# Where a tile's first norm is applied, how dense work is placed behind norms, and staggered down-projection pairs in a fused encoder layer on eight cores

**Trace summary.** The page is one execution under the profiler, slowest core; times in us unless marked ns, Lnnn a source line. Parts: engine busy times, 40 slices in busy tenths (PEclk is TensorE's granted clock), DMA queues, the critical chain, the costliest instruction groups (busy, mean ns, idle before and its releaser), DMA issues.

```text
span 4089.9 us, 66723 instructions; the slowest of 8 cores (4042.7 to 4089.9 us)
## 1 busy us (share of the span) xinstructions
PE 3352.1 (82%) x24299; PEld 2127.7 (52%) x24532; DVE 1677.6 (41%) x3408; ACT 1253.1 (31%) x2367; POOL 299.4 (7%) x384
## 2 busy tenths in 40 slices
PE   5758778898899889986989798979998887767774
PEld 2434554546454655465555555555656445544454
DVE  2124543364345443444454434543454334432124
ACT  1023133222434234423322233224332453232211
POOL 1110001100000000000000000000000000033300
PEclk9879989998999999997999899989998998888898
DMA  9997669954434444343545343534344324599966
GB/s 154 222 173 173 166 150 194 208 165 143 131 125 133 150 140 129 120 153 117 169 134 191 102 141 125 195 104 132 127 145 144 116 98 140 190 176 175 150 160 222
DMA packets 332964, 621.71 MB, mean 152 GB/s; under 512 B 86820, under 2 KB 206628, under 8 KB 325992
## 3 DMA queue, kind: packets, MB, share of 16 engines
q1 hardware_dynamic: 154936, 519.62, 38.3%
q0 software_dynamic: 177712, 97.82, 19.8%
HBM read 625.76 MB, written 89.39 MB: 175 GB/s over the span
## 4 chain that ended last, share of the span: by engine, by line
PE 66%; DMA 13%; DVE 11%; issue 5%; ACT 4%; POOL 1%; DVEq 0%; SPq 0%; ACTq 0%; POOLq 0%
PE ps L545 25%; PE ps L559 14%; PE ps L608 10%; PE ps L596 5%; PE ps L750 3%; DMA sb_ring<-w_gu 2%; PE ps L733 2%; DMA sb_ring<-w_dn 2%; PE ps L524 2%; DVE sb_r L1147 1%; DVE sb_r L1124 1%; DVE sb_st L1129 1%; ACT sb_xn L918 1%; DMA sb_ring<-scr_gu 1%; DMA sb_xn<-xp 1%
## 5 line engine op out<-in xcount | busy, mean ns | idle before, releaser
L545 PE MATMUL ps<-sb_xb,sb_ring 128*128 128x512 bf16 (+1 forms) x6150 | 1332.4, 370 | 113.0 <-DMA sb_ring<-w_gu 29.0
L545 PEld LDWEIGHTS ps<-sb_xb,sb_ring 128*128 128x128 bf16 x6336 | 590.8, 100 | 739.2 <-issue 170.9
L559 PE MATMUL ps<-sb_ring,sb_hT 128*128 128x256 bf16 x5808 | 706.3, 280 | 115.3 <-DVE sb_r L1124 70.4
L559 PEld LDWEIGHTS ps<-sb_ring,sb_hT 128*128 128x128 bf16 x5808 | 570.1, 100 | 216.2 <-issue 134.5
L1161 DVE SCALAR_TENSOR_TENSOR sb_sg<-sb_sg,ps 128x512 f32<-128x512 f32 (+1 forms) x396 | 253.3, 642 | 695.0 <-ACT sb_sg L934 694.9
L1098 ACT ACTIVATE sb_P<-ps,sb_alibi 128x128 bf16<-128x128 f32 (+3 forms) x912 | 385.9, 494 | 323.2 <-PE ps L733 323.1
L934 ACT ACTIVATE sb_sg<-ps 128x512 f32<-128x512 f32 (+1 forms) x396 | 222.4, 563 | 825.1 <-PE ps L545 756.5
L1124 DVE SCALAR_TENSOR_TENSOR sb_r<-ps,sb_r 128x512 f32<-128x512 f32 (+1 forms) x272 | 176.2, 671 | 550.6 <-PE ps L559 371.6
L1166 DVE TENSOR_TENSOR sb_hT<-ps,sb_sg 128x512 bf16<-128x512 f32 (+1 forms) x396 | 253.1, 645 | 297.7 <-PE ps L545 295.7
L608 PE MATMUL ps<-sb_ring,sb_mr 128*128 128x256 bf16 x2368 | 281.8, 283 | 20.6 <-DMA sb_ring<-w_v 16.1
L524 PE MATMUL ps<-sb_identb,sb_xn 128*128 128x128 bf16 x1056 | 100.2, 252 | 224.6 <-ACT sb_xn L918 201.5
(11 more groups left out here) (171 smaller groups left out, 2404.4 us busy)
## 6 DMA issues: line engine op xcount, KB each, us to landing
sb_ring<-scr_gu SPq DMA_DIRECT2D x352, 512.0 KB, 3.7
sb_ring<-scr_dn SPq DMA_DIRECT2D x176, 512.0 KB, 4.0
sb_ring<-scr_win SPq DMA_DIRECT2D x80, 512.0 KB, 4.4
sb_gb<-lng SPq DMA_DIRECT2D x36, 1024.0 KB, 7.3
sb_ring<-w_gu POOLq DMA_DIRECT2D x44, 512.0 KB, 16.5
scr_gu<-sb_ring SPq DMA_DIRECT2D x44, 512.0 KB, 7.9
sb_r<-xp SPq DMA_DIRECT2D x32, 512.0 KB, 8.3
y_p<-sb_r SPq DMA_DIRECT2D x32, 512.0 KB, 2.9
```

Source lines behind the costliest of these rows:

```text
L545: op = e.matmul(ps[:, 0:T], lhsT=s[:, c:c + 128], rhs=src[:, kc, 0:T], start=kc == 0, stop=kc == KC - 1)
L559: op = e.matmul(acc[b // 2][:, b % 2 * 256:b % 2 * 256 + 256], lhsT=hT[:, fc, b * 128:(b + 1) * 128], rhs=s[:, lin % 8 * 256:lin % 8 * 256 ...
```

**Old kernel.**

| | before |
|---|---|
| time, median of 3 (lowest to highest) | 4090.5 us (4085.0 to 4573.1) |
| profiled execution: its own time / span of its slowest core | 4091.5 / 4089.9 us |
| spans of the 8 cores | 4042.7 to 4089.9 us |
| granted TensorE clock of the slowest core (1 is full speed) | 0.931 |
| TensorE matmul busy | 3352.1 us (82%) |
| VectorE / ScalarE / GpSimd busy | 1677.6 / 1253.1 / 299.4 us |
| HBM traffic over the span | 175 GB/s |
| shares of the chain that ended last | PE 66%, DMA 13%, DVE 11%, issue 5%, ACT 4% |

**Computes.**

```python
# D_MODEL 1024, D_FF 2816, 4 heads, N_MEM 256, DEPTH 1; alpha = 2 ** 0.25
def swiglu_half(x, w_gu, w_down):
    gate, up = jnp.split(x @ w_gu, 2, axis=-1)
    return 0.5 * ((jax.nn.silu(gate) * up) @ w_down)

def trunk_layer(x, k_past, v_past, mem_k, mem_v, layer_idx, p):
    x = post_norm(x, swiglu_half(x, p['ffn1_w_gu'], p['ffn1_w_down']), p['ln1_g'], p['ln1_b'])
    z = x @ p['w_in']                      # q, k, v, gmlp u, gmlp v
    ...                                    # differential attention and spatial gating
    mix = jnp.concatenate([a, g_out], axis=-1) @ p['w_out']
    x = post_norm(x, mix, p['ln2_g'], p['ln2_b'])
    x = post_norm(x, cross_attention(x, mem_k, mem_v, p['cross_wq'], p['cross_wo']), p['ln3_g'], p['ln3_b'])
    x = post_norm(x, swiglu_half(x, p['ffn2_w_gu'], p['ffn2_w_down']), p['ln4_g'], p['ln4_b'])
    return x, k, v, v_rows

def post_norm(x, h, g, b):
    return layer_norm(ALPHA * x + h, g, b)
```

**Patch.**

- Norm 0 of a tile: its statistics close the phase before, as they did, but `lnb` and `lnc` now stand among the first gate and up units of the next phase, at set places in microseconds of dense work (1.75 to 20.5). The middle starts behind the last `lnc` of norm 0.
- Norm 2 is transposed at the end of its own phase, no longer at the start of the next.
- A unit of the middle now has a share, which is scaled, and a `follow`, a number of microseconds of dense work that stands behind it unscaled. Norms 1 and 2, the cross attention and the last head's closing have `follow`; attention, projections and gating have shares.
- A down projection runs its second pair of blocks one unit (four matmul steps) behind the first, and has 23 units, not 22. VectorE adds each pair to the residual at the unit where it ends, and takes the statistics of each pair then.
- Tile 1's casts to feature-major are moved into the opening phase, and prompt loads are issued later in a phase.
- The bias matmul of the gating reads 128 rows (95 of them zero), not 33.

```diff
 def dense_units(p):
...
-    def norm(gi, t, tail):
-        out = [(("lna", gi, t), 4.0)] + [(("lnb", gi, t, b), 2.4) for b in range(blocks(t))]
-        if tail:
-            out += [(("lnc", gi, t, b), 0.7) for b in range(blocks(t) + 1)]
-        return out
-
-    if 0 <= before <= SMP:
-        units += [(("lnc", 2, before, b), 0.7) for b in range(blocks(before) + 1)]
-        units += gu(2, before)
...
+    if before >= 0:
+        units += gu(2, before) + dn_and_xT(2, before, after if after <= SMP else None)
...
-        units += [(("xf", after), 0.01)] + dn(1, after)
-        units += norm(0, after, True)
+        units += [(("xf", after), 0.01)] + dn_and_xT(1, after, after + 1 if p < 0 else None) + [(("lna", 0, after), 0.01)]
     else:
         units += last
+    if 0 <= p <= SMP:
+        own = [(("lnb", 0, p, b), 1.75 + 3.5 * b) for b in range(blocks(p))] + [(("lnc", 0, p, b), 6.5 + 3.5 * b) for b in range(blocks(p) + 1)]
+        out, done = [], 0.0
+        own.sort(key=lambda u: u[1])
+        for u in units:
+            while own and own[0][1] <= done:
+                out.append((own.pop(0)[0], 0.5))
+            out.append(u)
+            done += u[1]
+        units = out + [(u, 0.5) for u, _ in own]
     return units
...
 def mid_units(t):
     units = []
+    def add(unit, share=0.0, follow=0.0):
+        units.append((unit, follow, share))
+
+    def norm(gi):
+        add(("lna", gi, t), follow=9.0 if t < SMP else 5.0)
+        for b in range(blocks(t)):
+            add(("lnb", gi, t, b), follow=3.0 if t < SMP else 4.0)
+            if b > 0:
+                add(("lnc", gi, t, b - 1), follow=0.8)
+        add(("lnc", gi, t, blocks(t) - 1), follow=1.6)
+        add(("lnc", gi, t, blocks(t)), follow=1.6)
...
-        units += [(("at", t, len(steps)), 1.0), (("af", t, 3), 5.0), (("ag", t, 3), 2.0), (("afT", t, 3), 2.0)]
-    units += [(("out", "wout", t, j), 0.0) for j in range(4)]
-    units += [(("lna", 1, t), 6.0)] + [(("lnb", 1, t, b), 2.2) for b in range(blocks(t))]
-    units += [(("lnc", 1, t, b), 0.8) for b in range(blocks(t) + 1)]
-    units += [(("qc", t, j), 0.3) for j in range(4)]
+        add(("at", t, len(steps)), follow=1.0)
+        add(("af", t, 3), follow=5.5)
+        add(("ag", t, 3), follow=2.5)
+        add(("afT", t, 3), follow=1.5)
+    for j in range(4):
+        add(("out", "wout", t, j))
+    norm(1)
+    for j in range(4):
+        add(("qc", t, j), 0.3)
...
         for hh in range(5):
-            units += [(("cx", t, hh), 2.4)]
+            add(("cx", t, hh), follow=3.4)
             if hh > 0:
-                units += [(("cT", t, hh - 1), 0.8)]
-    units += [(("out", "wo", t, j), 0.0) for j in range(4)]
-    units += [(("lna", 2, t), 0.0)] + [(("lnb", 2, t, b), 0.0) for b in range(blocks(t))]
+                add(("cT", t, hh - 1), follow=1.2)
+    for j in range(4):
+        add(("out", "wo", t, j))
+    norm(2)
     return units
...
 def schedule():
...
-        total, given = sum(w for _, w in mid), sum(d for _, d in dense)
+        if mid:
+            start = [u for u, _ in dense].index(("lnc", 0, p, blocks(p))) + 1
+            order += [("dense", p, u) for u, _ in dense[:start]]
+            dense = dense[start:]
+        follow, shares = sum(f for _, f, _ in mid), sum(s for _, _, s in mid)
+        scale = max(sum(d for _, d in dense) - follow, 0.0) / max(shares, 1.0)
         due, done = 0.0, 0.0
-        dense = list(dense)
-        for u, w in mid:
+        for u, f, s in mid:
             order.append(("mid", p, u))
-            due += w * given / total
+            due += f + s * scale
...
                     elif kind == "dn":
                         _, f, t, u = unit
-                        for lin in range(4 * u, 4 * u + 4):
...
+                        for n in range(4):
+                            for pr in range(pairs(t)):
+                                lin = 4 * (u - pr) + n
+                                if 0 <= lin < 4 * NFC:
+                                    down(unit, f, t, lin, pr)
...
+            def down(unit, f, t, lin, pr):
+                q, fc = lin // NFC, lin % NFC
+                if lin % 8 == 0 and pr == 0:
+                    slot[("dn", lin // 8 % 2)] = weights("dn%d" % f, lin // 8)
+                s, i = slot[("dn", lin // 8 % 2)]
+                if fc == 0:
+                    acc[pr] = take(dbank, ("dn", f, t, q, pr), [("xr", f, t, q, pr)])
+                pe.wait_ge("mul", f, t, fc)
+                for b in pblk(t, pr):
+                    op = e.matmul(acc[pr][:, b % 2 * 256:b % 2 * 256 + 256], lhsT=hT[:, fc, b * 128:(b + 1) * 128],
...
+                if lin % 8 == 7 and pr == pairs(t) - 1:
+                    names.append(done_with(unit, i))
...
-                            op = e.matmul(ps[:, g * 128:(g + 1) * 128], lhsT=onesB[0:33, :], rhs=bsb[wi][0:33, g * 128:(g + 1) * 128], start=False, stop=True)
+                            op = e.matmul(ps[:, g * 128:(g + 1) * 128], lhsT=onesB[:, :], rhs=bsb[wi][:, g * 128:(g + 1) * 128], start=False, stop=True)
...
-                    for b in range(blocks(t)):
-                        dve.wait_ge("xr", *key, pairs(t) - 1)
+                    dve.wait_ge("xr", *key, pr)
+                    for b in blks:
                         op = e.bn_stats(out=st6[f][:, b, q // 2, :], in_=x[:, b, (q - 1) * 256:(q + 1) * 256])
```

More of the change, by code:

```diff
@@ L112, in width, with pairs @@
     return 128 * blocks(t)
+def pairs(t):
+    return 2 if t < SMP else 1
 def attn_steps(t):
@@ L129, in dn, with dn_and_xT @@
     def dn(f, t):
-        return [(("dn", f, t, i), 0.55 if t == SMP else 1.75) for i in range(22)]
-    def norm(gi, t, tail):
-        out = [(("lna", gi, t), 4.0)] + [(("lnb", gi, t, b), 2.4) for b in range(blocks(t))]
-        if tail:
-            out += [(("lnc", gi, t, b), 0.7) for b in range(blocks(t) + 1)]
-        return out
-    if 0 <= before <= SMP:
-        units += [(("lnc", 2, before, b), 0.7) for b in range(blocks(before) + 1)]
-        units += gu(2, before)
[L141 to L149, removed]
+        return [(("dn", f, t, i), 0.55 if t == SMP else 1.75) for i in range(dn_units(t))]
+    def dn_and_xT(f, t, new):
+        d = dn(f, t)
+        if new is None:
+            return d
+        out = []
+        for b in range(blocks(new)):
+            out += d[5 * b:5 * b + 5] + [(("xT", new, b), 0.7)]
+        return out + d[5 * blocks(new):]
+    if before >= 0:
+        units += gu(2, before) + dn_and_xT(2, before, after if after <= SMP else None)
+    if p < 0:
         units += [(("xT", after, b), 0.7) for b in range(blocks(after))]
-    last = [(u, 0.01) for u, _ in norm(3, before, False)] if 0 <= before <= SMP else []
+    last = [(("lna", 3, before), 0.01)] + [(("lnb", 3, before, b), 0.01) for b in range(blocks(before))] if 0 <= before <= SMP else []
     if after <= SMP:
@@ L165, in mid_units, with dn_units @@
+    return units
+def dn_units(t):
+    return 21 + pairs(t)
 def mid_units(t):
     units = []
+    def add(unit, share=0.0, follow=0.0):
[8 more added lines that the diff above has]
+        add(("lnc", gi, t, blocks(t)), follow=1.6)
@@ L167, in mid_units @@
     if t < SMP and t % NQ == 0:
-        units += [(("mx", t, b), 0.3) for b in range(2)]
+        for b in range(2):
+            add(("mx", t, b), 0.3)
         for j in range(4):
-            units += [(("mk", t, j), 0.0)] + ([(("mkT", t, j - 1), 0.0)] if j > 0 else [])
+            add(("mk", t, j))
+            if j > 0:
+                add(("mkT", t, j - 1))
         for j in range(4):
-            units += [(("mv", t, j), 0.0)] + ([(("mkT", t, 3), 0.0)] if j == 0 else [])
-    units += [(("wq_", t, j), 0.3) for j in range(2)] + [(("wk_", t, j), 0.3) for j in range(2)]
@@ L174, in mid_units @@
-    units += [(("wv_", t, 0), 0.3), (("kT", t, 0), 0.3), (("wv_", t, 1), 0.3), (("kT", t, 1), 0.3)]
-    units += [(("wu_", t, j), 0.0) for j in range(2)] + [(("wg_", t, j), 0.0) for j in range(2)]
+            add(("mv", t, j))
+            if j == 0:
+                add(("mkT", t, 3))
+    for j in range(2):
+        add(("wq_", t, j), 0.3)
+    for j in range(2):
+        add(("wk_", t, j), 0.3)
+    for j in range(2):
+        add(("wv_", t, j), 0.3)
+        add(("kT", t, j), 0.3)
+    for k in ("wu_", "wg_"):
+        for j in range(2):
+            add((k, t, j))
@@ L176, in mid_units @@
     if t == SMP:
-        units += [(("ga", t), 4.0), (("gb", t, 0), 2.0), (("mix", t, 0), 1.0), (("qbd", t), 2.0)]
+        add(("ga", t), 4.0)
+        add(("gb", t, 0), 2.0)
+        add(("mix", t, 0), 1.0)
+        add(("qbd", t), 2.0)
         for b in range(NSMP):
             for jp in range(17):
-                units += [(("sk", t, b, jp), 0.8), (("ss", t, b, jp), 0.8)]
-            units += [(("ss", t, b, 17), 1.0), (("so", t, b), 2.0)]
-        units += [(("sf", t), 5.0), (("sfT", t), 2.0)]
+                add(("sk", t, b, jp), 0.8)
+                add(("ss", t, b, jp), 0.8)
```

(67 more changed lines are left out.)

18 lines of the change are left out of this document (10 added, 8 removed).

**Outcome.** The edit saved 1.1% of the run time.

| | before | after |
|---|---|---|
| fast executions | 4085 to 4090 us | 4044 to 4050 us |
| ratio of the fast runs, with its 95% interval | | 0.989 (0.986 to 0.993) |
| profiled execution: its own time / span of its slowest core | 4091.5 / 4089.9 us | 4044.4 / 4042.7 us |
| granted TensorE clock of the slowest core | 0.931 | 0.932 |
| TensorE matmul busy | 3352.1 us | 3361.7 us |

About 1.1% faster, some 45 us, where 210 were predicted. On a die (four of the eight cores) some executions run longer at a lower clock, before and after; the ratios here leave those out, which is why they differ from the ratio of plain medians.

What follows compares the result with a forecast made beforehand. The prediction took TensorE to bound the kernel, with matmuls for 3352 of 4090 us and the rest its waits. Waits gone, waits taken back and clock summed as 190 - 50 + 70 = 210 us, so 3880 us, between 3790 and 3980.

Steps and rivals of the forecast that it cites:

- waits of 190 us would go: TensorE's waits: 140 us of the norms', 35 of the 70 at the down projections' quarters, 15 of the cross attention's go.
- only 50 us would be taken back: Attention, lacking the moved dense work, waits more, and norm 0 shares VectorE with gate and up units: 50 us for both.
- the clock would give 70 us: Norm and cross attention stretches at full clock: 14 us less in each of eight phases, 70 of 112 us expected.
- VectorE would be pressed by norm 0 among gate units: Norm 0 beside gate and up units: a block and a pair of units cost VectorE 3.8 us for 3.5 of matmuls.
- the stagger would save 35 us of waits: Quarter boundaries of the down projections, where a bank waits for VectorE's residual: 35 of 70 us go through the stagger.
- The way to the other side: VectorE behind in gate units, attention unfilled, weight slots held longer: 190 us only move, some 50 added, 4140 us; slower: 0.03.

**Why the prediction was wrong.**

The prediction had 190 us of waits going, 50 us of new waits coming ("taken back") and 70 us of clock coming back, 210 in sum, for 3880 us. The kernel took 4044 to 4050 us (0.989 of before, interval 0.986 to 0.993). On the slowest core the three terms measured 186, some 130, and -10: matmuls filled 3362 us instead of 3352. The first was right; the second and the third were each 80 us too good, and they are the steps that failed.

**Main cause.** The change sets the dense matmuls behind norms in microseconds, and lets only the shares of attention and scan shrink when a phase has little dense work. In the last prompt tile's phase the attention kept 54 us of dense matmuls of 126, in the stream tile's phase the cache scan 59.5 of 80.5. From the end of the sixth full phase to the end of the run the kernel took 61 us longer (974 against 913, medians of the cores), which ate half of the 122 us won in the six full phases. Most of it was clock: on the slowest core matmuls filled 723 us there instead of 670, the rest of the time 253 instead of 246. With scaled shares put back in those two phases and in the opening one, and all else of the change kept, the kernel ran in 3959 to 3965 us, 0.968 of before, and took 903 us from the end of the sixth full phase on; put back in the stream phase alone it ran at 0.979, in the last prompt tile's alone at 0.980, and these two add up to nearly all of it.

This is about half of the miss, some 85 of 165 us. With the shares put back the kernel was 127 us faster than before, not 210: on its slowest core 97 us of waits were gone, where 140 net were forecast, and 33 us of matmul time, where 70 were. No run takes this other half apart.

**That waits of 190 us would go** was right: 186 went (norms 201.5 to 88.6, quarters 70.4 to 27.0, cross attention 33.7 to 4.0). The norms' part was 113, not 140: a wait for the copy back out of the bank, 46.0 us, took part of its place.

**That only 50 us would be taken back** is the first step that failed. It was one sum for the whole kernel, with attention named as the place, but read from a phase that has over 200 us of dense work. Some 130 us of new waits came: for the exponentials 9.9 became 50.2 us, for the weighted rows of the attention 14.9 became 29.0 and 1.4 became 18.2, for the gate's buffer 18.4 became 33.7, and for weights loaded from scratch 36.8 became 70.0. 35.9 of the 50.2 us lay in the last prompt tile's phase alone. By stretch, some 30 of the 130 us came in the opening, 30 in the six full phases and 70 behind them.

**That the clock would give 70 us** is the second. In the six full phases it did give: the clock rose from 0.95 to 0.98, and matmuls filled 2219 us instead of 2274, 55 less, or 9 in each, where 14 had been read from the longest of them. In the opening they filled 12 us more. Behind the six phases they filled 53 us more: in the cache scan the clock fell from 0.89 to 0.76 and in the last prompt tile's attention from 0.97 to 0.84. The mean stayed at 0.93. The prediction took the ends of the kernel as bound by DMA, so that their gaps would stay as they were. The scan was not: DMA was full in it, but with the clock raised by moved work, or even by 12 units of useless matmuls, the same loads passed in less time. The Trainium skill (TensorE: Matmul & The Clock Gate, What's actually happening) says that "the default state is throttled, and activity releases the throttle". The runs agree as to the second half of the sentence: with 96 useless matmuls added and nothing else changed, the scan's clock was 0.89 instead of 0.76, and a dense matmul took 424 instead of 511 ns. The share of busy time does not tell the scans apart, since matmuls at a lower clock are busy for longer: it was 210 of 280 us at 0.89 before, 213 at 0.76 after, 219 at 0.89 with the added matmuls. The matmuls recorded in these 280 us were 1912, 1728 and 1955.

**That VectorE would be pressed by norm 0 among gate units** (3.8 us of it for 3.5 us of matmuls) hardly came true: in the six full phases the gate units' waits for VectorE's two operations grew by 5 us (8.9 to 10.3 and 12.8 to 16.4). The gate's wait grew by 15 us over the whole run, but 13.6 of it is one wait near the end, in which the stream tile's gate units stand behind norm 3 of the last prompt tile on VectorE. The six full phases won 20 us each against the 26 that 210 us over eight phases had meant.

**That the stagger would save 35 us of waits** is not shown: the wait at the quarters fell by 43 us, but with the stagger alone undone it only rose from 27.0 to 37.5 us in the changed kernel and from 26.7 to 51.7 in the one with scaled shares, so the rest of the fall came from other parts of the change. In time, undoing it in the changed kernel could not be told from nothing; in the kernel with scaled shares it cost 19 us.

**The way to the other side** that was named, waits that only move, is what about two thirds came to: 130 of 186 us. It had put the time 50 us above before; the 122 us won in the six full phases kept it below.

Not put back alone, so not priced by any run: norm 0 among the gate units, norm 2 transposed in its own phase, the later prompt loads, and the bias matmul over 128 rows.

**What to carry to other kernels.**

Where one pool of filler matmuls is shared out over a phase, ask of the phase with the smallest pool what a fixed reservation leaves to the rest: here 26 us of filler behind each of two norms went with a gain of 20 us a phase in six phases and with a loss in the last two, and scaling in the phases with little filler nearly tripled the gain (1.1% to 3.2%). Count the filler for each phase from the order of units before reading any average. And a stretch in which TensorE is busy for three quarters of the time is not safe from the clock: in the scan, what filled its gaps was paid back on every matmul around it. When two kernels are compared at a mark inside the run, check that both marks are the same piece of work: here the order of norm 2 of the stream tile and norm 3 of the last prompt tile differs from kernel to kernel.

**What the runs showed of the hardware that was not expected.**

- Matmuls whose result nobody reads can shorten a stretch. 96 matmuls of 128x512 (21 us at full clock) spread over the scan raised its clock from 0.76 to 0.89 on the slowest cores and shortened the phase by 13 us.
- The same program can be granted different clocks on different cores there. With the scan's filler at 59.5 us one of eight cores had 0.84 instead of 0.75 or 0.76 and took 347 us up to norm 1 instead of 360 to 373; in another kernel with the same filler one core had 0.86 and 347 us, the others 0.75 to 0.78 and 367 to 388 us.
- The clock swings within a few steps. In the scan of the kernel after, eight PV matmuls (probabilities times values) take 0.66 us in one step and 1.08 in the next (start us, us, operation). The granted clock was 1.00, 2.4 GHz, from 3642 to 3645 us, 0.50, 1.2 GHz, from 3645.5 to 3655, and 1.00 from 3656 to 3658:

```profile
3642.57 0.66 PE L892 MATMUL ps<-sb_vSb,sb_P 128*64 128x129 bf16 x8
...
3645.55 1.08 PE L892 MATMUL ps<-sb_vSb,sb_P 128*64 128x129 bf16 x8
...
3656.94 0.66 PE L892 MATMUL ps<-sb_vSb,sb_P 128*64 128x129 bf16 x8
```
